# Sample-state products in 32-row pieces, and half of the delta rule's behind the first expert search

### Which function is being tuned?

```python
def _gla_recurrence(q, k, v, gk, s0):          # per chunk; L = 256 (prompt) or 8 (sample)
    ...
    S = jnp.exp(b_last)[..., None] * S + jnp.einsum('bshk,bshv->bhkv', kc * jnp.exp(b_last[:, None] - b), vc)

def _gdn_recurrence(q, k, v, g, beta, s0):     # the delta rule
    ...
    v_new = u - jnp.einsum('bhtk,bhkv->bhtv', w, S)
    ...
    S = jnp.exp(b_last)[..., None, None] * S + jnp.einsum('bshk,bhsv->bhkv', kc * jnp.exp(b_last[:, None] - b)[..., None], v_new)

def _mixer(a, ...):
    o1, s_gla_new = _gla_recurrence(q1, k1, v1, gk, s_gla)
    o2, s_gdn_new = _gdn_recurrence(q2, k2, v2, g, beta, s_gdn)
    ...
    o = jnp.concatenate([o1, o2], axis=-1).astype(a.dtype) @ w_out
    return o, s_gla_new, s_gdn_new, conv_new

def _peer(a, w_pq, sub_keys, u_tab, v_tab):
    q = (xb @ w_pq).reshape(PEER_BLOCK, PEER_HEADS, 2, PEER_HALF)
    s = jnp.einsum('thcd,hcnd->thcn', q, keys)
    sv, si = lax.top_k(s, PEER_TOPK)           # 16 of 128 keys, twice, then 16 of their 256 sums
    ...
    u = jnp.take(u_tab, idx, axis=0)
    hid = jax.nn.gelu(jnp.einsum('td,thkd->thk', xb, u))
    vv = jnp.take(v_tab, idx, axis=0)
    return jnp.einsum('thk,thkd->td', gate * hid, vv)

def _trunk(x, p, s_gla, s_gdn, s_conv, params):
    for i in range(DEPTH):
        mix, sg, sd, sc = _mixer(_rmsnorm(h, norm_mix[i]), ...)
        h = h + mix
        h = h + _peer(_rmsnorm(h, norm_ffn[i]), ...)
        h = h + sigmoid(_rmsnorm(h, norm_ple[i]) @ w_ple_gate[i] + b_ple_gate[i]) * (p[i] @ w_ple_proj[i])
```

### What was edited?

GLA's sample states: each product with all 128 rows becomes two products of 32 rows by 64 columns, since of the masked operand only the rows of four samples and one head are not zero. GDN's sample states: each of the eight products takes 32 rows instead of 64, and four of them, each with a bank of its own, form one call. The first call stands behind unit 1 (before: calls behind units 0, 1 and 2), the second behind the scores of the first search. VectorE adds the second call's products to the states behind the first half of the search, and unit 5 waits for that. The scaling of tile 0 (`scale_tile(0)`), before ahead of the search, comes behind these additions and unit 4's, ahead of the search's rest; the scores take the reciprocal root alone (`rstd_ready`). ScalarE's copy of tile 0 for the dot products waits for all of this. The store of the states goes out after the last addition, as before. GpSimd now issues two fours of u, then two of v, behind the store's end. The transposes of tile 0 use other banks, both behind unit 2, and semaphore `y_in` is merged into `opened`.

```diff
@@ -240,8 +240,8 @@
         DECAY_BANK, TAIL_BANK, K2_BANK = (0, 1, 7), (1, 2, 6), (6, 7, 0)
         Z_BANK, L2_BANK = (7, 6, 2, 0), (1, 2, 0)
         XT_BANK = [(6, 7), (2, 3), (6, 7)]
-        RAW_BANK = (5, 1, 2, 0)
-        STATE_BANK = ((2, 0), (2, 0), (4, 5), (2, 0))
+        RAW_BANK = (4, 7, 4, 7)
+        STATE_BANK = ((0, 1, 2, 5), (0, 2, 5, 6))
         KR = KD + 4
         ACC_BANK = (0, 2, 0)
         TURN_BANK = (6, 6, 0)
@@ -364,7 +364,6 @@
         aT_half = lsem("aT_half")
         unit_mm = lsem("unit_mm")
         unit_out = lsem("unit_out")
-        y_in = lsem("y_in")
         soft_ready = lsem("soft_ready")
         g_ready = lsem("g_ready")
         gate_mm = lsem("gate_mm")
@@ -437,6 +436,7 @@
         dS_ready = lsem("dS_ready")
         dvm_ready = lsem("dvm_ready")
         ds_decayed = lsem("ds_decayed")
+        rstd_ready = lsem("rstd_ready")
         ds_mm = lsem("ds_mm")
         ds_add = lsem("ds_add")
 
@@ -794,10 +794,13 @@
                             bass.IndirectOffsetOnAxis(ap=at, axis=0)).then_inc(v_loaded[n % G], 16)
 
                 gather_u(0)
+                pool.wait_ge(ds_mm, 8)
+                gather_u(1)
                 for done in stored[4:6]:
                     pool.wait_ge(done, 16 * (layer + 1))
                 gather_v(0)
-                for q4 in range(1, NQUAD):
+                gather_v(1)
+                for q4 in range(2, NQUAD):
                     gather_u(q4)
                     gather_v(q4)
 
@@ -917,7 +920,7 @@
                         for r in range(2):
                             own.after(act.activation(gb[:, r, :], ps[:, 6 + r, 0:NT], ACT.Identity,
                                                      bias=par[:, PAR_BG + r:PAR_BG + r + 1]))
-                        act.wait_ge(y_in, 1)
+                        act.wait_ge(opened, 4)
                         own.after(act.activation(soft[:, :, :], ypos[:, :, :], ACT.Abs))
                         own.settle()
                         own.after(act.activation(q_mid[:, :, :], gb[:, :, :], ACT.Abs))
@@ -1065,7 +1068,7 @@
                     act.wait_ge(q_mm, 1)
                     act.activation(qT[:, :, 0:P], bank(1, cols=2 * P).rearrange(
                         "p (c t) -> p c t", c=2), ACT.Copy).then_inc(q_out, 1)
-                    act.wait_ge(xn_ready, 1)
+                    act.wait_ge(rstd_ready, 1)
                     act.wait_ge(score_mm, 1)
                     act.activation(scores[:, 0:1, :, :].rearrange("p a b c -> p (a b c)"),
                                    ps[:, 1, 2 * P:2 * P + 2 * NK], ACT.Copy,
@@ -1091,7 +1094,9 @@
                     if i > 0:
                         act.wait_ge(u_free, G + TOPK * HP * i)
                     else:
-                        act.wait_ge(score_out, 1)
+                        act.wait_ge(xn_ready, 1)
+                        act.wait_ge(key_out, 1)
+                        act.wait_ge(ds_add, 8)
                     act.activation(x_bank, xn[:, i, :], ACT.Copy).then_inc(x_ready, 1)
 
                 def expert(q4):
@@ -1562,7 +1567,7 @@
                                             ad[:, 1, :].unsqueeze(1).to_broadcast([P, TILES, HD]),
                                             ALU.add))
                 own.settle()
-                dve.sem_inc(y_in, 1)
+                dve.sem_inc(opened, 1)
 
                 dve.wait_ge(gx_ready, 1)
                 own.after(dve.scalar_tensor_tensor(gb[:, :, :], gb[:, :, :], 0.0, q_mid[:, :, :],
@@ -1800,14 +1805,19 @@
 
                 dve.wait_ge(gvm_ready, 1)
                 dve.wait_ge(ds_decayed, 1)
-                def add_states(pair):
-
-                    half = pair % 2
-                    dve.wait_ge(ds_mm, pair + 1)
-                    for g_ in range(2):
-                        s_ = dSs[:, 4 * half:4 * half + 4, pair // 2 + 2 * g_, :]
-                        dve.tensor_tensor(s_, s_, bank(STATE_BANK[pair][g_]).rearrange(
+                def add_states(odd):
+
+                    for n in range(4):
+                        half, hd = n // 2, odd + 2 * (n % 2)
+                        dve.wait_ge(ds_mm, 4 * odd + n + 1)
+                        s_ = dSs[:, 4 * half:4 * half + 4, hd, :]
+                        dve.tensor_tensor(s_, s_, bank(STATE_BANK[odd][n]).rearrange(
                             "p (b v) -> p b v", b=4), ALU.add).then_inc(ds_add, 1)
+
+                def scale_tile(i):
+                    dve.scalar_tensor_tensor(xn[:, i, :], h[:, i, :], rstd[:, i:i + 1],
+                                             gain_row[:, :], ALU.mult, ALU.mult
+                                             ).then_inc(xn_ready, 1)
 
                 def raw_turn(m):
 
@@ -1832,16 +1842,12 @@
                     dve.wait_ge(mix_mm, n + 1)
                     dve.tensor_tensor(t, t, bank(MIX_BANK[n % 3], cols=WCOLS), ALU.add
                                       ).then_inc(mix_add, 1)
-                    if n == 0:
+                    if n == 1:
+                        out_norm(1, own, (2,))
                         add_states(0)
-                    if n == 1:
+                    if n == 2:
                         raw_turn(0)
-                        out_norm(1, own, (2,))
-                        add_states(1)
-                    if n == 2:
                         raw_turn(1)
-                        add_states(2)
-                        add_states(3)
                     if n == 3:
                         for m_ in (2, 3):
                             raw_turn(m_)
@@ -1850,15 +1856,18 @@
 
                         tile_rstd(i, i + 1, own)
                         if i == 0:
-                            dve.wait_ge(rows_loaded, 16)
-                        dve.scalar_tensor_tensor(xn[:, i, :], h[:, i, :], rstd[:, i:i + 1],
-                                                 gain_row[:, :], ALU.mult, ALU.mult
-                                                 ).then_inc(xn_ready, 1)
+                            dve.sem_inc(rstd_ready, 1)
+                        else:
+                            scale_tile(i)
 
                     if n == 3:
 
                         dve.sem_inc(u_free, G)
                         first_search(picks)
+                        add_states(1)
+                    if n == 4:
+                        dve.wait_ge(rows_loaded, 16)
+                        scale_tile(0)
                         first_search_rest(picks)
                     if n == 5:
                         for at in (1, 2, 3):
@@ -2171,8 +2180,12 @@
                         pe.wait_ge(l2_ln, n + 3)
                     else:
                         pe.wait_ge(gs_add, 1)
-                    mm(bank(L2_BANK[(n + 2) % 3]), k_tok[:, 2, P * r:P * (r + 1)],
-                       vmask[:, r, 4 * half:4 * half + 4, :]).then_inc(gs_mm, 1)
+                    for s_ in range(2):
+                        d0, r0 = 64 * s_, 64 * s_ + 32 * half
+                        ins = mm(ps[d0:d0 + 64, L2_BANK[(n + 2) % 3], :],
+                                 k_tok[r0:r0 + 32, 2, P * r + d0:P * r + d0 + 64],
+                                 vmask[r0:r0 + 32, r, 4 * half:4 * half + 4, :])
+                    ins.then_inc(gs_mm, 1)
 
                 pe.wait_ge(gs_add, 4)
                 for i in range(TILES):
@@ -2331,16 +2344,13 @@
                             ins = mm(heads(5, P, 64)[:, hd, :], vnew(2, 64)[:, hd, :],
                                      slot(SQK[2], 64)[:, hd, 0:64], False, False)
                         ins.then_inc(do_mm, 1)
-                def sample_states(pair):
-
-                    half = pair % 2
-                    if pair in (1, 3):
-                        pe.wait_ge(ds_add, 2 * min(pair, 2))
-                    for g_ in range(2):
-                        rows, hd = slice(64 * g_, 64 * g_ + 64), pair // 2 + 2 * g_
-                        ins = mm(bank(STATE_BANK[pair][g_]), kd[rows, 2, P * hd:P * (hd + 1)],
-                                 dvm_pair[hd % 2][rows, 4 * half:4 * half + 4, :])
-                    ins.then_inc(ds_mm, 1)
+                def sample_states(odd):
+
+                    for n in range(4):
+                        half, hd = n // 2, odd + 2 * (n % 2)
+                        r0 = 64 * (n % 2) + 32 * half
+                        mm(bank(STATE_BANK[odd][n]), kd[r0:r0 + 32, 2, P * hd:P * (hd + 1)],
+                           dvm_pair[odd][r0:r0 + 32, 4 * half:4 * half + 4, :]).then_inc(ds_mm, 1)
 
                 def turn_keys(at):
 
@@ -2380,7 +2390,10 @@
                 def turn_raw(m):
 
                     pe.wait_ge(mix_add, m + 1)
-                    pe.wait_ge(o_ready, 5)
+                    if m < 2:
+                        pe.wait_ge(o_ready, 6)
+                    else:
+                        pe.wait_ge(aT_half, KD // 2 + m - 1)
                     for k in (2 * m, 2 * m + 1):
                         ins = pe.transpose(heads(RAW_BANK[m])[:, k % 4, :],
```

(17 more changed lines are left out.)

### Where does the old version spend its time?

How to read it: one execution, slowest core, us unless ns; L and a number is a source line. 1 busy time by engine, 2 the same in 40 slices (tenths; PEclk the granted TensorE clock), 3 DMA queues, 4 the chain that set the end, 5 groups by cost and what they waited for, 6 DMA issues and landing times.

```text
span 2350.9 us, 26526 instructions
## 1 busy us (share of the span) xinstructions
PE 1718.9 (73%) x9170; PEld 912.4 (39%) x9170; DVE 1446.7 (62%) x3686; ACT 682.6 (29%) x1639; POOL 1303.6 (55%) x1389
## 2 busy tenths in 40 slices
PE   7999997776566655557799999877656566555576
PEld 5778763232112211113367687532221122111133
DVE  2555566566676776676525546656666766766765
ACT  3323332222222322222333423322222332312223
POOL 2022157567777777767400232566777777777772
PEclk9999998887768767777999999988887777677789
DMA  8320299999999999999863204999999999999995
GB/s 245 108 92 22 67 394 400 406 406 406 409 409 409 409 409 409 409 400 409 308 206 108 85 11 146 393 402 406 405 406 409 409 409 409 409 409 409 400 409 222
DMA packets 268443, 763.20 MB, mean 325 GB/s; under 512 B 27002, under 2 KB 99634, under 8 KB 268312
## 3 DMA queue, kind: packets, MB, share of 16 engines
q0 software_dynamic: 187424, 682.78, 73.5%
q1 hardware_dynamic: 80888, 78.74, 10.5%
HBM read 752.70 MB, written 8.72 MB: 324 GB/s over the span
## 4 chain that ended last, share of the span: by engine, by line
DMA 35%; PE 32%; POOL 15%; DVE 8%; issue 6%; ACT 3%; DVEq 0%; SPq 0%; POOLq 0%; ACTq 0%
DMA arena<-in_peer_u_dram,idx_u 34%; PE ps L1958 32%; POOL arena L783 9%; POOL arena L792 6%; DVE arena L1457 3%; ACT arena L1111 1%; DMA arena<-in_peer_v_dram,idx_u 0%; DVE arena L1650 0%; DMA out_dram<-arena 0%; DVE arena L1653 0%; DVE wgt L1465 0%; DVE arena L1344 0%; DVE top L1294 0%; DVE xn L1854 0%; ACT L860 0%
## 5 line engine op out<-in xcount | busy, mean ns | idle before, releaser
L1958 PE MATMUL ps<-arena 64*64 64x512 f32 (+6 forms) x5856 | 994.6, 690 | 577.6 <-ACT arena L1111 564.7
L1457 DVE CUSTOM_DVE_ANT_0 arena<-arena,ps 128x1024 f32<-128x1024 f32 x640 | 779.3, 1221 | 517.8 <-DMA arena<-in_peer_u_dram,idx_u 498.3
L1958 PEld LDWEIGHTS ps<-arena 64*64 64x64 f32 (+4 forms) x5856 | 390.7, 180 | 1120.9 <-issue 954.9
L792 POOL DMA_INDIRECT arena<-in_peer_v_dram,idx_u x640 | 603.1, 942 | 303.2 <-PE ps L1958 163.4
L783 POOL DMA_INDIRECT arena<-in_peer_u_dram,idx_u x640 | 607.0, 948 | 247.5 <-issue 171.3
L1958 PE MATMUL ps<-aT,wring 128*128 128x320 f32 (+1 forms) x1280 | 368.6, 444 | 2.4 <-ACT aT L1086 2.4
L1103 ACT ACTIVATE gelu<-hid 128x4 f32<-128x4 f32 x160 | 32.9, 205 | 1086.5 <-DVE hid L1457 1086.5
L1958 PEld LDWEIGHTS ps<-aT,wring 128*128 128x128 f32 x1280 | 244.5, 197 | 147.6 <-issue 59.0
L1958 PE MATMUL ps<-wring,aT 128*128 128x256 f32 (+1 forms) x1024 | 207.2, 384 | 3.3 <-ACT aT L1177 1.7
L1111 ACT ACTIVATE arena<-ident,wgt 128x128 f32<-128x128 f32 x512 | 163.4, 390 | 72.3 <-DVE wgt L1465 72.3
L1958 PEld LDWEIGHTS ps<-wring,aT 128*128 128x128 f32 (+1 forms) x1024 | 161.5, 176 | 55.6 <-issue 31.7
(11 more groups left out here) (347 smaller groups left out, 1347.6 us busy)
## 6 DMA issues: line engine op xcount, KB each, us to landing
wring<-in_w_in_dram SPq DMA_DIRECT2D x28, 1024.0 KB, 6.0
wring<-in_w_peer_q_dram SPq DMA_DIRECT2D x18, 1024.0 KB, 18.7
arena<-in_peer_u_dram,idx_u POOLq DMA_INDIRECT x640, 16.2
arena<-in_peer_v_dram,idx_u POOLq DMA_INDIRECT x640, 15.9
wring<-in_w_out_dram SPq DMA_DIRECT2D x8, 1024.0 KB, 4.9
wring<-in_w_ple_gate_dram SPq DMA_DIRECT2D x8, 1024.0 KB, 16.9
arena<-in_state_gdn_dram POOLq DMA_DIRECT2D x2, 2048.0 KB, 18.9
out_dram<-arena SPq DMA_DIRECT2D x2, 2048.0 KB, 8.8
```

The costliest lines, as they stand in the source:

```text
L792: pool.indirect_dma_start(vrow[:, n % G, :], None, v_l, bass.IndirectOffsetOnAxis(ap=at, axis=0)).then_inc(v_loaded[n % G], 16)
L1457: dve.tensor_tensor_reduce(out=urow[:, n % G, :], in0=urow[:, n % G, :], in1=x_bank, scale=1.0, scalar=0.0, op0=ALU.mult, op1=ALU.add, acc ...
L1958: return pe.matmul(out, lhsT, rhs, start=start, stop=stop, skip_group_check=True)
```

### How long did it take before?

| | before |
|---|---|
| time, median of 3 runs | 2352.82 us (2352.29 to 2363.68) |
| span of the profiled execution | 2350.9 us |
| TensorE busy | 1718.9 us (73%) |
| VectorE busy | 1446.7 us (62%) |
| ScalarE busy | 682.6 us (29%) |
| GpSimd busy | 1303.6 us (55%) |
| chain that ended last | DMA 35%, TensorE 32%, GpSimd 15%, VectorE 8%, issue 6%, ScalarE 3% |
| store of GDN sample states (2048 KB), issue to landing | 8.8 us, median of 2 |
| DMA rate in the gather stages | about 400 to 409 GB/s |

### Did it help?

The kernel now needs 0.9% more time.

The change makes the kernel slower: 2376.26 us (median of 6, 2374.28 to 2394.03), and against the runs of before on the same chips (median of 6, 2359.72 us) a ratio of 1.009, 95% interval 1.0069 to 1.0111. The runs of before themselves spread from 2352.29 to 2368.61 us over the study, so the ratios say more than the medians. The profiled execution has a span of 2374.7 us, where before it was 2350.9 us.

What follows compares the result with a forecast made beforehand. TensorE's output units and VectorE's searches bound the layer up to the second search, then DMA's steady gathers. The 3.7 us saved is given back behind the first search; about 2 us lost a layer, twice, gives 2357 us, between 2347 and 2367.

Steps and rivals of the forecast that it cites:

- The layer's end hangs on the second search, not on the first.: Second search needs all twelve output units and its indices start the steady gathers; a gain counts only if unit 11 ends earlier.
- Four products of 32 rows run in the time of two of 64 rows.: Ahead of the first search: the one added call of four pieces runs side by side in about 1.13 us.
- The search starts 3.7 us earlier.: First search: 4.8 us of calls and waiting removed, 1.1 us added; start near 1443.3 instead of 1446.96.
- Unit 5 of the output projection waits 5.3 us for the additions.: TensorE behind unit 4: done by 1447.3, idles 5.3 us until four additions of 2.48 us let unit 5 start near 1452.6.
- The store takes 8.8 us, so the last v rows land 1.5 us later than before, and that hides behind TensorE's own delay of about 2 us.: Store issued near 1452.6 takes 8.8 us; v landing ends near 1474.6 instead of 1473.1, hidden by units 6 to 9 coming 2.2 us later.
- The strongest way to the other side: Additions early enough that unit 5 hardly waits: 3.7 us of both layers come through, 2345.5 us; no separate chance given.

### Why was the prediction wrong?

The forecast was 2357 us, between 2347 and 2367: slower by about 2 us in each layer. The direction was right, the size about five times too small: 0.9% of 2352.82 us are 21 us, where 4 us were forecast. The kernel took 2376.26 us, and the profiled span grew by 23.8 us, about 12 us in each layer.

**The main cause: the store of the delta rule's sample states is issued 1.5 us after the first expert gather instead of ahead of the search, lands in 19.1 us instead of 8.8 us beside them, and the first gathers of v wait for its end.** GpSimd stood still 11.45 us in layer 2, TensorE 6.18 us in front of the v products, and all that follows (the last two output units, the norms, the second search, the steady gathers) came later: the second query by 12.2 us in layer 1 and 11.8 us in layer 2, counted from the start of the stage. Delaying this store alone in the kernel before, with nothing else changed, gave a ratio of 1.0076 (1.0048 to 1.0105) against 1.009 (1.0069 to 1.0111) for the whole change. Issuing it early in the changed kernel, with the same bytes, products and additions (the states it stores lack half of the products), brought the time down to a ratio of 1.0011 (0.9992 to 1.0031).

Point by point:

- *The layer's end hangs on the second search, not on the first.* Right. The first search started 3.3 us earlier relative to its stage (in layer 2 at 1456.13 against 1446.96 us, with the stage itself 12.5 us later), and none of it was kept.
- *Four products of 32 rows run in the time of two of 64 rows.* Right: 1.14 us against 1.13 us; four products of 64 rows had taken 1.99 us. The Trainium skill, TensorEngine Tiling (Array Packing), Theoretical Speedup, gives up to twofold speed for at most 64 rows and up to fourfold for at most 32; the trace agrees, with the same 1.1 us for twice the products.
- *The search starts 3.7 us earlier.* Nearly: 3.3 us. The first call waited 0.62 us for VectorE, which the sum left out.
- *Unit 5 of the output projection waits 5.3 us for the additions.* Right in size (5.19 us), but 2 us more are lost that the sum put at nothing: at 1465.43 us, behind that idle time, unit 5 took 5.67 us instead of 3.7 us. The windows of the changed kernel around it show the clock (us, busy time and instruction counts of each engine, granted clock, DMA share, GB/s):

```profile
1461.00:1466.00 5.00, 0.57 (x2) 0.51 (x3) 4.86 (x14) 0.00 (x0) 1.88 (x2) 0.66 0.09 14
1466.00:1471.00 5.00, 5.00 (x17) 4.05 (x16) 4.69 (x18) 3.74 (x6) 3.78 (x5) 0.66 1.00 300
1472.00:1487.00 15.00, 14.22 (x68) 12.22 (x66) 7.96 (x16) 1.48 (x5) 2.94 (x4) 1.00 1.07 390
```

  The granted clock's mean is 0.66 over the ten microseconds of idle and slow unit, a mixture of its two levels of 2.4 and 1.2 GHz, and 1.00 in the units behind. With unit 5 not waiting, units 4 and 5 ran in 7.17 us together, at a granted clock of 1.00. With unit 5 freed of the wait alone, by another bank for the fourth product, the time stayed as it was (ratio 1.0084 against 1.009): what TensorE gained it waited away in front of v, 11.37 us of idle time in layer 1 instead of 5.76.
- *The store takes 8.8 us, so the last v rows land 1.5 us later than before, and that hides behind TensorE's own delay of about 2 us.* This is the step that failed. The mechanism was named, v waiting for a store issued behind the additions, but the duration was a median of two stores that had run before any gather. Its new place was beside eight gathers of 128 rows of 4 KB and the loads of the next weights: in the 20 us from its issue the DMA engines moved 351 GB/s with a share of 1.01, so they were full, and the 2 MB shared them; in the 10 us around the store in before the share was 0.79. First the window of the changed kernel, then that of before:

```profile
1465.00:1485.00 20.00, 19.57 (x88) 17.04 (x89) 14.15 (x37) 5.68 (x11) 6.96 (x7) 0.89 1.01 351
```

```profile
1438.00:1448.00 10.00, 9.53 (x72) 8.92 (x71) 5.40 (x17) 3.24 (x6) 0.00 (x0) 1.00 0.79 223
```

  At 19.3 us instead of 8.8 us the term was short by 10.5 us a layer, which is about the whole miss: up to the second query the loss was 12.2 and 11.8 us against the 2 us a layer of the forecast, and with the store early 3.6 and 3.0 us were left. The Trainium skill, DMA: Bandwidth & Descriptors, Queues, rings and completion order, says that each DMA engine takes turns between the queues that have work, a packet at a time; the trace does not show the turns, but fits them: in layer 2 the same transfer on the plain queue took 19.3 us beside gathers on the other and 9.0 us ahead of them.
- *The strongest way to the other side, the 3.7 us of both layers coming through, if unit 5 hardly waits.* It came through in part once the second call was put back ahead of the search: with the 32-row pieces and the late scaling of tile 0 kept, the kernel took 2350.78 us, a ratio of 0.9969 (0.9953 to 0.9985). So the rest of the change was worth having, and the place of the second call, which made the store late, was not. With the second call behind the search, unit 5's freedom alone did not bring it.

Open: a kernel with the second call behind the search, the store early and unit 5 free was not run, so whether that order could beat the one with both calls ahead is not known. Nor was what the lower clock in unit 5 costs by itself, or what the 32-row pieces gain by themselves.

### To carry to other kernels

A transfer's duration belongs to the place where it was measured: when a change moves a store or a load, cost it with the traffic of its new place, by its bytes together with all that is in flight there, and look for whoever waits for its end. Work that is moved off a chain takes along everything that is released behind it; here a search that starts 3.3 us earlier was paid for with a 2 MB store among the gathers, which alone, in the kernel before, cost over 10 us a layer. And when two waits stand in front of the same step, removing the shorter one gains nothing, as the freed unit 5 showed.

### What did the hardware show that was not expected?

The same 2 MB store landed in 8.8 us ahead of the gathers, in 11.5 us beside one 1 MB load, in 15.0 us beside four gathers, and in 19.1 us beside eight (the last two with weight loads beside them too; each figure is the median of two layers). With unit 5 waiting 5.19 us, TensorE's granted clock averaged 0.66 over that wait and the unit behind it, and the unit took 5.67 us instead of 3.7 us; with no wait there, the two units ran in 7.17 us together.
